# A hybrid encoder layer on eight cores: four modulation slices first, the other eight beside the first tile's SSD blocks

## The edit

Four slices, 0 to 3 (shift and scale of the first normalisation), go to four buffers of their own ahead of tile 0. The other eight come in halves of 1 MB, in two buffers, at steps of tile 0's SSD pieces, on all engines. `mod_done` is split by normalisation. Tile 0's activations are loaded once, into the residual buffer, and normalised from there. The scaling of the output weights moves from VectorE and the SyncE queue to GpSimd and its queue, in half slabs, and stands ahead of the casts of the output and first MLP weights. The input weights have a semaphore for each two casts. The identity is made ahead of the casts, and the state's clearing ahead of the first tile. The gate rows are built in the gate tiles and go to DRAM part by part; the last norm's weights are loaded later, as their buffer holds the modulation row.

```diff
-    wada_st = [G1[:, 0:8192].bitcast(F32), G1[:, 8192:16384].bitcast(F32)]
-    wo_st = [G2[:, 0:4096].bitcast(F32), G2[:, 4096:8192].bitcast(F32)]
...
+    wada_st = [G1[:, 0:8192].bitcast(F32), G1[:, 8192:16384].bitcast(F32), G2[:, 0:8192].bitcast(F32),
+               catT[:, :, :].rearrange("p k t -> p (k t)").bitcast(F32)]
+    wada_h = [xres[:, 4:6, :].rearrange("p r d -> p (r d)"),
+              hTt[1][:, :, :].rearrange("p k t -> p (k t)").bitcast(F32)]
+    modrow = fnwb[0:6, 0:512]
+    wo_st = [xst[:, :], ytm[:, :]]
+    wo_b = [segb[:, 0:1024], segb[:, 1024:2048]]
...
+    def ada_half_at(u):
+        return (u - 2) // 3 if u >= 2 and (u - 2) % 3 == 0 and (u - 2) // 3 < 16 else None
+    def ada_T_at(u):
+        return 4 + (u - 7) // 6 if u >= 7 and (u - 7) % 6 == 0 and (u - 7) // 6 < 8 else None
# TensorE
+        def ada_half(h):
+            sl = 4 + h // 2
+            key = ("ada", 0, sl)
+            q.wait_ge(s(f"wadah{h % 2}"), 16 * (h // 2 + 1))
+            pt = group(key, "act") if h % 2 == 0 else bank(dense.bank[key])
...
-        for sl in range(12):
+        for sl in range(4):
             ada(sl)
+            ada_T(sl)
         norm_T(tiles[0], 0, 0)
         norm_T(tiles[0], 0, 1)
         in_proj(tiles[0], None)
...
         for u in range(80):
             for p, b in pieces_at(tiles[0], u):
                 piece(tiles[0], p, b)
+            if ada_half_at(u) is not None:
+                ada_half(ada_half_at(u))
+            if ada_T_at(u) is not None:
+                ada_T(ada_T_at(u))
# GpSimd
+            name = f"cast_win{i // 2}" if kind == "win" else "cast_" + kind
...
+        def wout_scaled():
+            for i in range(9):
+                if i < 8:
+                    if i >= 2:
+                        q.wait_ge(s("wo_scaled"), i - 1)
+                    sl, half = (2, 3, 6, 7)[i // 2], i % 2
+                    e.dma_start(out=wo_st[i % 2], in_=wsrc["wout"][sl][:, half * 1024:(half + 1) * 1024]).then_inc(
+                        s(f"wo_load{i % 2}"), 16)
+                if i:
...
+                    e.dma_start(out=scr["wout"][sl][:, half * 1024:(half + 1) * 1024], in_=wo_b[k % 2]).then_inc(
+                        s(f"wo_store{k % 2}"), 16)
+            for i in (0, 1, 4, 5):
+                cast("wout", i)
...
+            if gb == 0:
+                q.wait_ge(s("wo_store0"), 16 * 4)
+                q.wait_ge(s("wo_store1"), 16 * 4)
...
         hist_in(tiles[0])
+        wout_scaled()
+        for i in range(16):
+            cast("wff1", i)
         mixer_in(tiles[0])
# SyncE
+                elif kind == "win":
+                    q.wait_ge(s(f"cast_win{i // 2}"), 32)
...
+        x_load(tiles[0], 0)
+        for sl in range(4):
+            e.dma_start(out=wada_st[sl], in_=wada_d[sl]).then_inc(s(f"wada{sl}"), 16)
         for b in range(1, 4):
             x_load(tiles[0], b)
+        for dst, o in ((g1b, R_BG1), (g2b, R_BG2), (gbb, R_B2)):
+            e.dma_start(out=dst[0:6, :], in_=rows_d[0:1, o:o + 1024].partition_broadcast(6)).then_inc(s("row_load"), 16)
+        slabs_to(15)
...
+        for h in range(12):
+            ada_half(h)
+        x_stage(tiles[1], 0)
+        gate_out(g1b, 0, 2, 0)
+        gates(tiles[0], "g1")
+        ada_half(12)
+        x_stage(tiles[1], 1)
+        ada_half(13)
+        x_stage(tiles[1], 2)
+        ada_half(14)
+        ada_half(15)
+        x_stage(tiles[1], 3)
+        slabs_to(15 + R)
+        gate_out(gbb, 2048, 5, 2)
+        gates(tiles[0], "gb")
+        gate_out(g2b, 1024, 5, 1)
+        gates(tiles[0], "g2")
```

More of the change, by code:

```diff
@@ L269, in ada @@
             q.wait_ge(s("silu_c"), 1)
-            q.wait_ge(s("setup_pool"), 1)
-            q.wait_ge(s(f"wada{sl % 2}"), 16 * (sl // 2 + 1))
+            q.wait_ge(s(f"wada{sl}"), 16)
             key = ("ada", 0, sl)
             pt = group(key, "act")
-            stv = wada_st[sl % 2].rearrange("p (k n) -> p k n", k=8)
+            stv = wada_st[sl].rearrange("p (k n) -> p k n", k=8)
             for kc in range(8):
@@ L277, in ada, with ada_T @@
             group_end(key, ins)
+        def ada_half(h):
[3 more added lines that the diff above has]
+            pt = group(key, "act") if h % 2 == 0 else bank(dense.bank[key])
+            stv = wada_h[h % 2].rearrange("p (k n) -> p k n", k=4)
+            for k4 in range(4):
+                kc = 4 * (h % 2) + k4
+                ins = e.matmul(pt[0:6, :], lhsT=cT[:, kc, :], rhs=stv[:, k4, :], start=kc == 0, stop=kc == 7)
+            if h % 2:
+                group_end(key, ins)
+            else:
+                ins.then_inc(s("ada_half"), 1)
+        def ada_T(sl):
+            q.wait_ge(s("setup_ident"), 1)
             pT = bank(xb.take(q, ("ada", sl), s("mod"), sl + 1))
-            q.wait_ge(s("ev_act"), evd[key])
+            q.wait_ge(s("ev_act"), evd["ada", 0, sl])
             for j in range(4):
@@ L358, in conv @@
             XBC = XBC_p if t.isp else XBC_s
+            q.wait_ge(s("setup_pool"), 1)
             q.wait_ge(s("xbc_hist"), t.t + 1)
@@ L612, in stats @@
             if part == 0:
-                q.wait_ge(s("x_stage"), 16 * (n + 1))
-                src = xst[0:t.RQ, :]
+                if t.t == 0:
+                    q.wait_ge(s(f"x{b}"), 16)
+                else:
+                    q.wait_ge(s("x_stage"), 16 * (n - 3))
+                src = xst[0:t.RQ, :] if t.t else xres[0:t.RQ, b, :]
             else:
@@ L644, in h_evict @@
             n = 2 * t.t + p
-            q.wait_ge(s("mod_done"), 1)
+            q.wait_ge(s(f"mod_done{part}"), 1)
             q.wait_ge(s(f"norm_T{part}"), 2 * n + 1)
@@ L859, in act_program, with ada @@
         e.activation(out=cT[:, :, :], in_=cT[:, :, :], func=AF.Silu).then_inc(s("silu_c"), 1)
-        for sl in range(12):
+        def ada(sl):
             pt = dense_in(("ada", 0, sl))
@@ L864, in act_program @@
             e.activation(out=modrow, in_=pt[0:6, :], func=AF.Identity).then_inc(s("ev_act"), 1)
-        q.wait_ge(s("setup_pool"), 1)
+        q.wait_ge(s("setup_eps"), 1)
+        for sl in range(4):
+            ada(sl)
         for p in range(2):
@@ L875, in act_program @@
                 piece(tiles[0], p, b)
+            if ada_half_at(u) is not None and ada_half_at(u) % 2:
+                ada(4 + ada_half_at(u) // 2)
             norm_steps(tiles[1], u)
@@ L899, in xnorm @@
             c = 4 * part + b
-            src = xst[0:t.RQ, :] if part == 0 else xres[0:t.RQ, n % NX, :]
+            src = xst[0:t.RQ, :] if part == 0 and t.t else xres[0:t.RQ, n % NX, :]
             q.wait_ge(s(f"rstd{part}"), n + 1)
@@ L1129, in dve_program, with ada @@
         q.wait_ge(s("vec_load"), 16)
-        q.wait_ge(s("row_load"), 48)
-        for sl in range(12):
+        def ada(sl):
             q.wait_ge(s("ada_T"), sl + 1)
@@ L1138, in dve_program @@
             if sl in (4, 5, 10, 11):
-                o = {4: 0, 5: 512, 10: 1024, 11: 1536}[sl]
+                dst = g1b if sl < 6 else g2b
+                o = 512 * (sl % 2)
+                q.wait_ge(s("row_load"), 48)
                 q.wait_ge(s("ev_act"), evd["ada", 0, sl])
-                e.tensor_tensor(out=grow[:, o:o + 512], in0=modrow, in1=brow[:, o:o + 512],
+                e.tensor_tensor(out=dst[0:6, o:o + 512], in0=modrow, in1=dst[0:6, o:o + 512],
                                 op=ALU.add).then_inc(s("gate_row"), 1)
-        q.wait_ge(s("gate_row"), 4)
@@ L1144, in dve_program @@
[L1144 to L1164, removed]
@@ L1165, in dve_program, with norm_scale @@
-        q.wait_ge(s("setup_pool"), 1)
+            if sl == 3:
+                norm_scale(0, 8, V_NMW, 4)
+            if sl == 9:
+                norm_scale(1, 32, V_NFW, 10)
+            if sl == 11:
+                q.wait_ge(s("gate_row"), 4)
+                e.tensor_tensor(out=gbb[0:6, :], in0=g2b[0:6, :], in1=gbb[0:6, :], op=ALU.mult).then_inc(s("gate_row"), 1)
+        def norm_scale(part, j0, vec, n):
+            q.wait_ge(s("mod"), n)
+            e.tensor_scalar(out=wm[part][:, :, :], in0=mod[:, j0:j0 + 8, :], scalar1=1.0, scalar2=None,
+                            op0=ALU.add).then_inc(s(f"scale{part}"), 1)
+            q.wait_ge(s(f"scale{part}"), 1)
+            e.tensor_tensor(out=wm[part][:, :, :], in0=wm[part][:, :, :],
+                            in1=vecs[:, vec:vec + 8].unsqueeze(2).to_broadcast([128, 8, 6]),
+                            op=ALU.mult).then_inc(s(f"mod_done{part}"), 1)
@@ L1174, in dve_program @@
                 piece(tiles[0], p, b)
+            if ada_T_at(u) is not None:
+                ada(ada_T_at(u))
             norm_steps(tiles[1], u)
@@ L1189, in cast @@
         def cast(kind, i):
-            e.dma_start(out=scr[kind][i], in_=wsrc[kind][i]).then_inc(s("cast_" + kind), 16)
+            name = f"cast_win{i // 2}" if kind == "win" else "cast_" + kind
+            e.dma_start(out=scr[kind][i], in_=wsrc[kind][i]).then_inc(s(name), 16)
+        e.memset(ident_f[:, :], 0.0)
```

(92 more changed lines are left out.)

## The computation

```python
def trunk_layer(x, c, ...):
    mod = (jax.nn.silu(c) @ w_ada + b_ada)[:, None, :]
    sh1, sc1, g1, sh2, sc2, g2 = jnp.split(mod, 6, axis=-1)
    h = rms_norm(x, norm_mix_w) * (1.0 + sc1) + sh1
    proj = h @ w_in                                # 1024 -> 3600
    u, z, xbc, dt_raw = jnp.split(proj, ...)
    ya, new_pool = pool_mixer(u, ...)              # trailing windows 2/4/8/16, linear map per group
    yb, new_conv, new_h = ssd_mixer(z, xbc, dt_raw, ...)   # conv, chunked scan, gate, norm * ssd_norm_w
    x = x + g1 * (jnp.concatenate([ya, yb], axis=-1) @ w_out)
    h = rms_norm(x, norm_ffn_w) * (1.0 + sc2) + sh2
    f = jnp.square(jax.nn.relu(h @ w_ff1 + b_ff1)) @ w_ff2 + b_ff2
    x = x + g2 * f
    return x, new_pool, new_conv, new_h            # x then takes a final rms_norm
```

## The kernel as it stood

| | |
|---|---|
| median of 3 runs | 4402.85 us (4400.4 to 4404.55) |
| profiled execution, its time | 4396.2 us |
| its span on the slowest core | 4394.7 us (cores 4383.3 to 4394.7) |
| TensorE matmul busy | 3851.0 us, 88% |
| VectorE, ScalarE, GpSimd busy | 2011.5, 1692.2, 1015.4 us |
| TensorE in the first five of 40 slices | 0, 4, 5, 7, 4 tenths, then 9 |
| granted clock in these slices | 9, 7, 7, 7, 6 tenths, then 9 |
| DMA in these slices | 9, 9, 5, 4, 5 tenths |
| chain that ended last | TensorE 79%, VectorE 5%, DMA 5%, issue 4%, ScalarE 3% |

### Profiler output for the unedited kernel

One profiled execution on the slowest core, in us unless ns is written; L12 is line 12 of the kernel. 1 busy time (PEld: TensorE's weight loads), 2 busy tenths in 40 slices (PEclk: granted clock), 3 DMA queues, 4 the chain that ended last, 5 costly groups with the idle time before them and its releaser, 6 DMA issues.

```text
span 4394.7 us, 65591 instructions; the slowest of 8 cores (4383.3 to 4394.7 us)
## 1 busy us (share of the span) xinstructions
PE 3851.0 (88%) x21416; PEld 1844.3 (42%) x21416; DVE 2011.5 (46%) x2927; ACT 1692.2 (39%) x3565; POOL 1015.4 (23%) x827
## 2 busy tenths in 40 slices
PE   0457499999999999999999999999999999999796
PEld 0013244444444444444444444444444444444443
DVE  0014355455455554544555455554454545545342
ACT  0013244444434353535344444434353435343332
POOL 4002122221304131313122131403131313122130
PEclk9777699999999999999999999999999999999797
DMA  9954543434453535343443544453435344443547
GB/s 128 165 203 123 116 143 135 168 134 164 144 173 130 174 129 173 121 168 135 152 161 135 174 142 163 137 180 126 172 120 177 130 163 141 153 142 122 161 142 232
DMA packets 176882, 664.94 MB, mean 151 GB/s; under 512 B 20454, under 2 KB 26982, under 8 KB 173686
## 3 DMA queue, kind: packets, MB, share of 16 engines
q1 hardware_dynamic: 174780, 633.98, 42.6%
q0 software_dynamic: 1776, 26.77, 4.9%
HBM read 647.83 MB, written 66.35 MB: 163 GB/s over the span
## 4 chain that ended last, share of the span: by engine, by line
PE 79%; DVE 5%; DMA 5%; issue 4%; ACT 3%; another core or an unknown queue 3%; DVEq 0%; SPq 0%; ACTq 0%
PE ps L314 31%; PE ps L560 20%; PE ps L527 8%; PE ps L341 5%; PE ps L366 4%; DVE ps L1055 2%; PE ps L276 2%; PE ps L296 1%; DMA sb_G<-w_ada_r 1%; PE ps L428 1%; PE ps L376 1%; DMA sb_xst<-xp 1%; ACT sb_xn L621 1%; DVE sb_xres L1063 1%
## 5 line engine op out<-in xcount | busy, mean ns | idle before, releaser
L314 PE MATMUL ps<-sb_hTt,sb_ring 128*128 128x512 bf16 (+1 forms) x7072 | 1520.0, 371 | 49.9 <-ACT sb_G L668 25.0
L560 PE MATMUL ps<-sb_ring,sb_G 128*128 128x512 bf16 (+1 forms) x4160 | 971.1, 387 | 47.9 <-DVE sb_xres L1063 41.0
L314 PEld LDWEIGHTS ps<-sb_hTt,sb_ring 128*128 128x128 bf16 x7072 | 664.2, 100 | 810.1 <-issue 73.0
L560 PEld LDWEIGHTS ps<-sb_ring,sb_G 128*128 128x128 bf16 (+1 forms) x4160 | 404.1, 99 | 534.7 <-issue 100.8
L1311 POOL TENSOR_TENSOR sb_G<-sb_G 128x512 bf16<-128x512 bf16 (+1 forms) x272 | 277.8, 1022 | 967.4 <-ACT sb_G L839 935.3
L527 PE MATMUL ps<-sb_ring,sb_catT 128*128 128x512 bf16 (+1 forms) x2080 | 462.2, 380 | 27.7 <-DVE sb_xres L1063 18.6
L839 ACT ACTIVATE sb_G<-ps,sb_vecs 128x512 bf16<-128x512 f32 (+1 forms) x544 | 347.8, 661 | 235.6 <-PE ps L314 231.8
L1091 DVE TENSOR_TENSOR sb_G<-sb_G 128x512 bf16<-128x512 bf16 (+1 forms) x272 | 203.3, 747 | 346.6 <-ACT sb_G L839 346.6
L527 PEld LDWEIGHTS ps<-sb_ring,sb_catT 128*128 128x128 bf16 (+1 forms) x2080 | 199.8, 98 | 286.7 <-issue 61.5
L1297 POOL TENSOR_TENSOR sb_xres<-sb_xres,sb_gbb 128x1024 f32<-128x1024 f32 (+1 forms) x65 | 152.6, 2348 | 679.6 <-DVE sb_xn L902 627.5
L752 ACT ACTIVATE sb_ynb<-sb_ytm 128x512 bf16<-128x512 f32 (+1 forms) x136 | 85.7, 630 | 553.6 <-DVE sb_ytm L1009 553.6
(11 more groups left out here) (137 smaller groups left out, 3992.1 us busy)
## 6 DMA issues: line engine op xcount, KB each, us to landing
sb_ring<-wff_b SPq DMA_DIRECT2D x544, 512.0 KB, 3.9
sb_ring<-win_b SPq DMA_DIRECT2D x238, 512.0 KB, 3.8
sb_ring<-wout_b SPq DMA_DIRECT2D x136, 512.0 KB, 3.7
sb_xst<-xp SPq DMA_DIRECT2D x64, 512.0 KB, 4.3
sb_xres<-xp SPq DMA_DIRECT2D x64, 512.0 KB, 5.5
y_p<-sb_xres SPq DMA_DIRECT2D x64, 512.0 KB, 5.7
sb_G<-w_ada_r SPq DMA_DIRECT2D x12, 2048.0 KB, 9.8
wff_b<-wff_r POOLq DMA_DIRECT2D x32, 512.0 KB, 43.8
```

Of the source, the lines that this page charges most:

```text
L314: ins = e.matmul(pt[:, 0:t.T], lhsT=wv[:, kc, jj * 128:(jj + 1) * 128], rhs=h[:, kc, 0:t.T], start=kc == 0, stop=kc == 7)
L560: ins = e.matmul(pt[0:t.RQ, :], lhsT=aT[:, kc, b * 128:b * 128 + t.RQ], rhs=wv[:, k4, :], start=kc == 0, stop=kc == 31)
```

## On the chip

The kernel now needs 1.8% less time.

The changed kernel takes 4325.4 us in the median (lowest 4319.4), the kernel before 4402.83 us: a ratio of 0.982, 95% interval 0.9801 to 0.9839, so some 79 us less. Some executions are disturbed on one die or on both and take 100 to 700 us more: all ratios here leave them out, the median of four has one in it, and the last experiment's chain, from such an execution, is that of a core on the undisturbed die.

A forecast was written before the change was run, and what follows sets the result against it. It took the stage ahead of the first output projection as bound by DMA and waits between transfers: 365 us of engine time at 85% fill starts that projection near 430 us, 95 us earlier, giving 4308 us, range 4265 to 4365.

The forecast's parts named there:

- The first input projection would start near 130 us, 210 us earlier: Head of the kernel: only four slices, the activations and fifteen casts stand ahead, so it starts near 130 us, not 339.52.
- The sum of fifteen casts at 4.2 us and 10 MB on the other queue: Ahead of the first input projection: casts at 4.2 us each plus 31 us for 10 MB on the hardware queue, 94 us.
- Casts run all the time ahead of the first output projection: Before 525.07 us: GpSimd-queue weight casts slow loads sharing the DMA engines; a 2 MB slice takes 9.8 us in the median.
- Most of that would be given back: First tile's blocks: 16 MB, 36 casts and output-weight scaling still move; of some 210 us, 95 us remain at the output projection.
- 365 us of engine time, 85% filled: 430 us: Up to the first output projection: 365 us of both queues' DMA work at 85% fill, so it starts near 430 us.
- the forecast's sum: Both queues' 386 us of engine time, less about 15 us for the next tile and 6 us for activations: 365 us.
- Nothing behind changes: Behind the start of the first output projection: the kernel's time stays as before.
- The strongest way to slower: First tile: sixteen halves and four activation loads at 20 us each; output projection near 610 us, kernel 4488 us; slower 0.05.

The follow-up runs named there:

- the last experiment: The changed kernel with the sixteen casts of the first MLP matrix back at the head, beside the four slices; ratio 0.9823 to the kernel before.

## Looking back

### Why the prediction was right, and where its terms were off

Forecast were 4308 us, in a range of 4265 to 4365; measured were 4325.4 us. The main cause of the outcome: before the first output projection the DMA engines of the slowest core have 373 us of packets to move before the change and 400 us after it, and the change keeps the DMA engines 88% busy up to there where they were 71% busy, because eight of the twelve modulation slices come while the first tile is worked on. With these eight slices put back ahead of the tile (the input weights' slabs behind them) and all else as changed, the DMA engines were 78% busy, the output projection started at 504 us instead of 454, and only 0.45% of the 1.8% gain was left.

- *The first input projection would start near 130 us, 210 us earlier.* It started at 133.9 us, 205.6 us earlier. The sum of fifteen casts at 4.2 us and 10 MB on the other queue gave 94 us, and 130 us with the last slice's work; the last slice's product started at 109.1 us, so the sum was 15 us short and what followed it took less than allowed. Making each slab wait for all fourteen casts left the time as it was (0.9818 against 0.982): the casts were done in time, and the head's end is the fourth slice.
- *Casts run all the time ahead of the first output projection, and a 2 MB slice at 9.8 us is one of the loads that crawl beside them.* This was misread. In the kernel before, the GpSimd queue moved nothing from 205 to 280 us, and the seven slices issued there landed in 8.2 us in the median. What this stretch shows is unused DMA time (54% busy), of the kind that the change fills.
- *Most of that would be given back, since 16 MB of slices and 36 casts still have to move.* Of 205.6 us 71.3 us were left at the output projection. The time went into waits beside casts. Without the sixteen casts of the second MLP matrix, whose slabs were then read from the first matrix's scratch, waits of 24, 28 and 21 us shrank to none, 8 and 5 us, and the kernel took another 58 us less.
- *365 us of engine time, 85% filled: 430 us.* This is the step that was off: the output projection started at 453.8 us. The 85% was a choice without a row behind it; 88% were measured. The work was 0.88 x 454 = 400 us, 35 us more than the sum had. The amount of data was right and its price was not. The GpSimd queue took 55.5% of 454 us = 252 us, against 38.5% of 560 us = 216 us before. Of this, 22 us are the scaling of half the output weights, which moved there (33.07 MB instead of 26.77); the 51 casts took the other 230 us, 4.5 us each instead of 4.2. The SyncE queue took 32.0% of 454 us = 145 us for 42.13 MB, 3.4 us a MB, where it had 30.4% of 560 us for 55.54 MB, 3.1 us a MB. At the old prices the casts and the 48.4 MB of both queues' other transfers come to 364 us, which is the forecast's sum; so the scaling's move cost only some 3 us, and about 30 us came from transfers that took longer than before, on both queues. Without the sixteen casts of the second MLP matrix the SyncE queue's MB took 3.3 us, which points to casts and loads that now run beside each other more of the time; no run shows that this is all of it. The 35 us of work are 40 us at 88%; the better fill took 15 of them back, so the two misses partly cancelled, which was luck.
- *Nothing behind changes.* From there to the end it is 3866 us against 3868 us.
- *The strongest way to slower, all sixteen halves and four activation loads at 20 us each.* Loads beside casts did take 20.5 to 28 us, and up to 99 us from issue to landing with other loads ahead of them in the queue; but eight of the sixteen halves came in gaps without casts, at 5 to 7 us each, as the casts of the second MLP matrix come in groups of four and run out.

The rival that the gain came from the casts of the first MLP matrix, which no longer stand in the head, is out: with them back in the head the first projection started at 193 us, the output projection at 450 us, and the ratio was 0.9823. About 0.45% remains for what the change does besides (activations loaded once, scaling moved, gate rows in parts); these were not told apart.

### What to carry to other kernels

When a start-up phase is a mix of transfers and work, add up the DMA engines' packet time up to the first mark where the steady state begins, and divide by the fill that the new order can reach; moving the first projection forward by 206 us was worth 79 us, because that sum did not shrink (373 us before, 400 us after). Two things in this sum have to be guessed: the fill, which was 71 to 88% in the kernels of this case, and the price of a transfer, which rose by some 8% where casts and loads were laid closer together. Then look for loads on the chain that share the engines with casts: taking sixteen of those casts away was worth another 58 us here; placing them where no load is awaited was not tried. A cast order that only shifted the wait from one load to another was worth nothing.

### What the runs showed of the hardware

The load's time beside casts goes by its packets and not by its bytes. While casts ran without a break, the changed kernel's two queues, GpSimd's with casts (q0) and SyncE's with loads (q1), moved packets one for one (170 to 290 us: packets, MB, share of 16 engines):

```profile
q0 software_dynamic: 704, 11.54, 84.2%
q1 hardware_dynamic: 704, 4.19, 14.4%
```

The kernel before, from 20 to 80 us, shows the same:

```profile
q0 software_dynamic: 496, 5.80, 85.8%
q1 hardware_dynamic: 496, 0.81, 4.6%
```

A packet is here what the profile counts as one; packets of 4 bytes, 16 for each transfer, are in the count. A pair takes 120 us x 16 engines / 704 = 2.7 us. Between 294 and 320 us, nearly free of casts, SyncE's queue carried little but halves: 637 packets for 4.66 MB, so about 143 for a half, 9 on each engine; 9 x 2.7 us = 24 us, and the trace has 24.29 us for a half of 1 MB issued beside casts. A staged activation of 512 KB, half the bytes, took 20.54 us. These two waits could also have ended because a group of four casts ran out. But the same holds where casts did not run out: a 512 KB slab landed at 195.0 us, and behind it in the queue the pooling slab of 512 KB landed 22 us later, then three halves of 1 MB 27, 24 and 26 us after one another.

A cast's packet also took longer where loads ran beside it. In the kernel before, from 404 to 450 us, the GpSimd queue moved 255 packets of casts in 61.2% of the engines' time and the SyncE queue nothing: 0.612 x 46 us x 16 / 255 = 1.77 us for a packet, against 0.842 x 120 us x 16 / 704 = 2.30 us in the stretch beside loads above.

The Trainium skill, "DMA: Bandwidth & Descriptors", section "Queues, rings and completion order", says that a DMA engine takes turns between the queues that have work, a packet at a time; the equal counts of 704 and 704 agree, if the page's packet is what the profile counts. A cast's packets hold 11.54 MB / 704 = 16 KB on average (the trace has 352 of 32 KB and 352 of 4 bytes), so the loads that the tensor work waited for got 14.4% of the engines' time and the casts 84.2%.
